# adaLN rows: one VectorE addition with the bias, four column matmuls, and four pieces of g1 ahead of q0

**Profile.** One profiled execution on the slowest core, in us unless ns is written; L12 is line 12 of the kernel. 1 busy time (PEld: TensorE's weight loads), 2 busy tenths in 40 slices (PEclk: granted clock), 3 DMA queues, 4 the chain that ended last, 5 costly groups with the idle time before them and its releaser, 6 DMA issues.

```text
span 1001.3 us, 8887 instructions; the slowest of 8 cores (991.7 to 1001.3 us)
## 1 busy us (share of the span) xinstructions
PE 660.0 (66%) x2904; PEld 242.8 (24%) x2904; DVE 266.4 (27%) x416; ACT 156.9 (16%) x348; POOL 178.8 (18%) x161
## 2 busy tenths in 40 slices
PE   0667579799889779978677535555555555455553
PEld 0313054356345432223122201111111111111111
DVE  4100003103041010020211785333333333333334
ACT  0620053111011110110021112111111111111110
POOL 4000000000000000000000325634435344524300
PEclk9966558679999879999869955656676665775665
DMA  8999997999999999999999999999999999999992
GB/s 258 348 335 343 337 324 230 325 344 340 334 341 337 341 347 329 338 343 345 331 341 343 330 338 344 338 335 337 343 332 343 336 340 338 329 339 345 340 331 75
DMA packets 46438, 327.10 MB, mean 327 GB/s; under 512 B 5977, under 2 KB 5977, under 8 KB 6771
## 3 DMA queue, kind: packets, MB, share of 16 engines
q1 hardware_dynamic: 26157, 189.56, 56.2%
q0 software_dynamic: 18560, 134.23, 39.5%
q10 hardware_dynamic: 1676, 2.75, 0.8%
HBM read 325.99 MB, written 0.52 MB: 326 GB/s over the span
## 4 chain that ended last, share of the span: by engine, by line
DMA 66%; PE 22%; SPq 5%; issue 2%; DVE 2%; ACT 1%; POOL 1%; ACTq 0%; DVEq 0%; POOLq 0%
DMA gathered<-peer_v,expert 28%; DMA slot<-w_ada 19%; DMA slot<-w_in 8%; DMA gathered<-peer_u,expert 8%; SPq L394 5%; PE ps L949 4%; PE ps L1018 4%; DMA slot<-w_q 3%; PE ps L1111 3%; PE ps L1238 3%; PE ps L997 2%; PE ps L1100 1%; PE ps L1073 1%; PE ps L971 1%; PE ps L1000 1%
## 5 line engine op out<-in xcount | busy, mean ns | idle before, releaser
L1238 PE MATMUL ps<-gathered,diag 128*64 128x512 f32 x512 | 208.4, 961 | 166.9 <-DMA gathered<-peer_v,expert 166.9
L879 DVE SCALAR_TENSOR_TENSOR gathered<-gathered,u_twice 128x2048 f32<-128x2048 f32 x64 | 146.8, 2294 | 242.0 <-DMA gathered<-peer_u,expert 239.5
L450 POOL DMA_INDIRECT gathered<-peer_u,expert x64 | 89.1, 1392 | 678.2 <-DVEq L871 541.8
L949 PE MATMUL ps<-slot,cond 128*1 128x512 f32 x768 | 129.9, 788 | 97.8 <-DMA slot<-w_ada 97.8
L1238 PEld LDWEIGHTS ps<-gathered,diag 128*64 128x64 f32 x512 | 51.4, 197 | 324.1 <-issue 324.0
L450 POOL DMA_INDIRECT gathered<-peer_v,expert x64 | 78.7, 1230 | 82.1 <-PE ps L1238 45.2
L600 ACT ACTIVATE acts<-dots 128x1 f32<-128x1 f32 x64 | 13.0, 203 | 304.3 <-DVEq L882 304.1
L949 PEld LDWEIGHTS ps<-slot,cond 128*1 128x1 f32 x768 | 15.5, 84 | 183.5 <-issue 182.8
L1018 PE MATMUL ps<-slot,y_t 128*64 128x512 f32 x128 | 33.3, 676 | 14.4 <-DMA slot<-w_out 7.5
L1018 PE MATMUL ps<-slot,u_t 128*64 128x512 f32 x128 | 32.1, 652 | 9.9 <-DMA slot<-w_q 9.9
L997 PE MATMUL ps<-slot,u_own 128*64 128x512 f32 x128 | 32.7, 634 | 3.7 <-DMA slot<-w_in 3.7
(11 more groups left out here) (228 smaller groups left out, 449.6 us busy)
## 6 DMA issues: line engine op xcount, KB each, us to landing
slot<-w_ada SPq DMA_DIRECT2D x96, 1024.0 KB, 22.0
slot<-w_in SPq DMA_DIRECT2D x44, 1024.0 KB, 23.2
slot<-w_out SPq DMA_DIRECT2D x16, 1024.0 KB, 29.7
slot<-w_q SPq DMA_DIRECT2D x16, 1024.0 KB, 30.6
xn<-x_nat SPq DMA_DIRECT2D x4, 1024.0 KB, 13.6
slot<-w_kt SPq DMA_DIRECT2D x4, 1024.0 KB, 15.6
sk_t<-subkeys ACTq DMA_DIRECT2D x1, 1024.0 KB, 11.4
gathered<-peer_u,expert POOLq DMA_INDIRECT x64, 42.1
```

The costliest lines, as they stand in the source:

```text
L450: pool.indirect_dma_start(gathered[s][:, :], None, (pu_d if table == "u" else pv_d)[:, :], bass.IndirectOffsetOnAxis(ap=expert[:, j:j + 1] ...
L879: order.link(dve.scalar_tensor_tensor(gathered[s][:, :], gathered[s][:, :], 1.0, u2_twice[:, :], ALU.mult, ALU.mult, accum_out=dots[:, j:j ...
L949: mm = pe.matmul(ps[32 * c:32 * c + 1, ADA_BANK, :], cond[:, k:k + 1], w[:, c, :], start=k == 0, stop=k == KD - 1)
L1238: mm = pe.matmul(outs[c], diag[:, j % DIAGS, :], gathered[s][:, c * CH:(c + 1) * CH], start=j == 0, stop=j == PICKS - 1)
```

**Timings so far.**

- median of 3 runs: 1003.29 us (1001.45 to 1004.63)
- the profiled execution: 1002.83 us; span of its slowest core 1001.3 us (all cores 991.7 to 1001.3)
- TensorE busy: 660.0 us (66%)
- VectorE, ScalarE, GpSimd busy: 266.4, 156.9, 178.8 us
- read from HBM: 325.99 MB, 326 GB/s over the span
- chain that ended last: DMA 66%, PE 22%, SPq (SyncE's queue) 5%, issue 2%, DVE 2%, ACT 1%, POOL 1%

**Reference program.**

```python
mod = silu(c) @ W_ada + b_ada                      # (1, 2048) @ (2048, 12288)
sh1, sc1, g1, sh2, sc2, g2 = split(mod, 6)
u = LN(x) * (1 + sc1) + sh1
gb, gc, hin, q, k, v, o, gates = split(u @ w_in + b_in)
y = concat(gb * conv3(gc * hin), sigmoid(o) * headnorm(mLSTM_bidir(q, k, v, gates))) @ w_out
x = LN(alpha * x + g1 * y) * ln1_w + ln1_b
u = LN(x) * (1 + sc2) + sh2
# PEER: 8 heads, top 16 of 128 x 128 experts each, rows of peer_u and peer_v gathered
x = LN(alpha * x + g2 * PEER(u)) * ln2_w + ln2_b
```

**Patch.** The product of a W_ada piece is made with weights padded from 1 to 32 columns (`cond_pad`, 31 of them zero), so that PSUM bank 7 is written on all 128 partitions. The biases move to partitions 0, 32, 64 and 96 of `mods`, and VectorE makes the row by one addition of the bank and `mods` in place of ScalarE's four copies. `ada_columns` picks four partitions at once (`ident[:, 0:P:32]`), so that 4 matmuls of 4 output columns each stand for 16 of one column; the readers of the columns reorder them. `sel` goes, and `gate_sum` moves to another place in SBUF. In LOADS and on TensorE four of g1's 16 pieces stand ahead of q0, and the other 12 are spread over the 8 key tiles.

```diff
--- before.py
+++ after.py
@@ -68,12 +68,19 @@
     return [(c, q) for q in range(PARTS) for c in chunks]
 
 
+EARLY = 4
+
+
+def g1_pieces(i):
+
+    return EARLY + i * (KD - EARLY) // (KD // 2), EARLY + (i + 1) * (KD - EARLY) // (KD // 2)
+
+
 def key_loads():
-    return [load for i in range(KD // 2) for load in
-            ([("kt", i // 2)] if i % 2 == 0 else []) + ada_loads("g1", 2 * i, 2 * i + 2)]
-
-
-LOADS = (ada_loads("sc1") + ada_loads("sh1") + chunk_loads("q0") + key_loads() + ada_loads("sc2") + pair_loads("o0", "o1")
+    return [load for i in range(KD // 2) for load in ([("kt", i // 2)] if i % 2 == 0 else []) + ada_loads("g1", *g1_pieces(i))]
+
+
+LOADS = (ada_loads("sc1") + ada_loads("sh1") + ada_loads("g1", 0, EARLY) + chunk_loads("q0") + key_loads() + ada_loads("sc2") + pair_loads("o0", "o1")
          + ada_loads("sh2") + pair_loads("v0", "v1") + quad_loads("hin0", "hin1", "gc0", "gc1") + pair_loads("gb0", "gb1")
          + pair_loads("out0", "out2") + pair_loads("out1", "out3") + ada_loads("g2", 0, 8) + pair_loads("wq0", "wq2")
          + pair_loads("wq1", "wq3") + ada_loads("g2", 8))
@@ -253,7 +260,7 @@
         sk_t = at("sk_t", [P, 2 * PH, NK], PR)
 
         mods = at("mods", [P, 7, CH], V)
-        sel, gate_sum = at("sel", [P, NC, OWN], V + 14 * KB), at("gate_sum", [P, P], V + 15 * KB)
+        cond_pad, gate_sum = at("cond_pad", [P, KD, 32], V + 14 * KB), at("gate_sum", [P, P], GT)
         u2_twice = at("u2_twice", [P, D], V)
         x_halo = at("x_halo_sb", [HALO, D], V + 24 * KB)
         q_tok = at("q_tok", [P, CH // 2], GT + 14 * KB)
@@ -406,14 +413,13 @@
             order.mark(pool.memset(ones[:, :], 1.0))
             order.mark(pool.memset(mods[:, :, :], 0.0))
             order.mark(pool.memset(u_own[:, :, HALO:UOWN], 0.0))
-            order.mark(pool.memset(sel[:, :, :], 0.0))
+            order.mark(pool.memset(cond_pad[:, :, :], 0.0))
             order.mark(pool.memset(gate_sum[:, :], 0.0))
             order.mark(pool.memset(b_gate[:, :], 0.0))
             order.mark(pool.memset(fold[:, :], 0.0))
             order.settle()
             pool.sem_inc(mods_clear, 1)
             for c in range(NC):
-                order.link(pool.memset(sel[32 * c:32 * c + 2, c, :], 1.0))
                 order.link(pool.affine_select(out=gate_sum[:, :].rearrange("p (g m) -> p g m", m=32)[:, :, 0:HEADS],
                                               in_=gate_sum[:, :].rearrange("p (g m) -> p g m", m=32)[:, :, 0:HEADS],
                                               compare_op=ALU.not_equal, fill=1.0, base=-32 * c,
@@ -461,7 +467,7 @@
                 act.dma_start(dst, src).then_inc(small_in, 16)
             act.wait_ge(mods_clear, 1)
             for c in range(NC):
-                act.dma_start(mods[32 * c + 1:32 * c + 2, 0:6, :], b_ada_d[c:c + 1]).then_inc(mods_in, 16)
+                act.dma_start(mods[32 * c:32 * c + 1, 0:6, :], b_ada_d[c:c + 1]).then_inc(mods_in, 16)
                 act.dma_start(mods[32 * c:32 * c + 4, 6, :], ln_d[c]).then_inc(mods_in, 16)
 
             def ready(name):
@@ -473,14 +479,6 @@
                 order.link(act.activation(dst, src, func, **more))
                 act.sem_inc(bank_free[BANK[name]], 1)
                 act.sem_inc(sem_kept, 1)
-
-            def ada_row(v):
-                act.wait_ge(ada_done, ADA.index(v) + 1)
-                for c in range(NC):
-                    order.mark(act.activation(mods[32 * c:32 * c + 1, ADA.index(v), :], ps[32 * c:32 * c + 1, ADA_BANK, :],
-                                              ACT.Copy))
-                order.settle()
-                act.sem_inc(row_made[v], 1)
 
             def root(n, width, rows=P):
                 act.wait_ge(sqrt_asked, n)
@@ -501,8 +499,6 @@
                 n = min(6, KD - 6 * i)
                 copied(f"halo{i}", halo_kept, u_own[:, 6 * i:6 * i + n, 0:HALO],
                        bank(f"halo{i}")[:, 0:n * HALO].rearrange("p (k t) -> p k t", t=HALO))
-            ada_row("sc1")
-            ada_row("sh1")
             act.wait_ge(mod_cols, 2)
             for k in range(KD):
                 act.activation(u_t[:, k, :], u_t[:, k, :], ACT.Identity, scale=sc1_c[:, k:k + 1],
@@ -523,12 +519,10 @@
                 if i == 5:
                     act.wait_ge(gate_step, 2)
                     act.activation(g_b[:, :, :], g_b[:, :, :], ACT.Exp, scale=-1.0).then_inc(gate_act, 1)
-            ada_row("g1")
             for name, dst in (("own_m", m_own), ("own_e", em_own)):
                 copied(name, own_kept, dst[:, :, :], bank(name).rearrange("p (d n) -> p d n", d=2))
             act.wait_ge(d_made, 1)
             act.activation(p_w[:, :, :, :], p_w[:, :, :, :], ACT.Exp, scale=-1.0).then_inc(e_made, 1)
-            ada_row("sc2")
             copied("o", og_made, og[:, :], bank("o"), ACT.Sigmoid)
             act.wait_ge(pn_made, 1)
             act.dma_start(x1[:, :], x_own_d).then_inc(x_own_in, 16)
@@ -544,7 +538,6 @@
                 order.settle()
                 act.sem_inc(bank_free[BANK[f"pu{i}"]], 1)
                 act.sem_inc(pux_kept, 1)
-            ada_row("sh2")
             root(2, 2)
 
             def kept_row(name, sem_kept, row, func=ACT.Copy, **more):
@@ -604,8 +597,6 @@
                     n = GATHER[("v", j - DIAGS)]
                     act.wait_ge(gather_free[n % G_SLOTS], n // G_SLOTS + 1)
                 act.activation(diag[:, j % DIAGS, :], pair[:, :], ACT.Copy, scale=wgt[:, j:j + 1]).then_inc(diag_made, 1)
-                if j == ROW_PICK:
-                    ada_row("g2")
                 if 0 < j - ROW_PICK - ROW_LAG <= 2:
                     i = j - ROW_PICK - ROW_LAG - 1
                     copied(f"g2r{i}", row_kept["g2"], g2_row[:, i * CH:(i + 1) * CH], bank(f"g2r{i}"))
@@ -628,6 +619,12 @@
                                   ).then_inc(sqrt_asked, 1)
                 dve.wait_ge(sqrt_made, n)
                 order.link(dve.reciprocal(rstd[0:rows, 0:width], rstd[0:rows, 0:width]))
+
+            def ada_row(v):
+                dve.wait_ge(mods_in, 16 * 2 * NC)
+                dve.wait_ge(ada_done, ADA.index(v) + 1)
+                row = mods[:, ADA.index(v), :]
+                dve.tensor_tensor(row, ps[:, ADA_BANK, :], row, ALU.add).then_inc(row_made[v], 1)
 
             def folded_root(n, asked):
 
@@ -647,7 +644,8 @@
                 order.mark(dve.bn_aggr(mv[0:rows, n, :], stat[0:rows, n, :, :]))
 
             dve.wait_ge(c_sigd, 1)
-            dve.tensor_tensor(cond[:, :], cond[:, :], c_raw[:, :], ALU.mult).then_inc(cond_made, 1)
+            dve.wait_ge(mods_clear, 1)
+            dve.tensor_tensor(cond_pad[:, :, 0], cond[:, :], c_raw[:, :], ALU.mult).then_inc(cond_made, 1)
 
             order.mark(dve.memset(mv[:, 4, :], 1.0))
             for n in range(NT):
@@ -661,8 +659,12 @@
             dve.wait_ge(b_gate_in, 16 * 4)
             dve.wait_ge(const_made, 1)
 
+            def column(name):
+                return bank(name)[:, 0:KD].rearrange("p (b c) -> p c b", c=NC)
+
+            ada_row("sc1")
             ready("sc1")
-            order.link(dve.tensor_scalar(sc1_c[:, :], bank("sc1")[:, 0:KD], 1.0, None, ALU.add))
+            order.link(dve.tensor_scalar(sc1_c[:, :].rearrange("p (c b) -> p c b", c=NC), column("sc1"), 1.0, None, ALU.add))
             dve.sem_inc(bank_free[BANK["sc1"]], 1)
             dve.sem_inc(mod_cols, 1)
             dve.wait_ge(halo_kept, 3)
@@ -671,8 +673,9 @@
             order.mark(dve.tensor_tensor(own_hot[:, :, :], mask[:, :, 0, :], mask[:, :, 1, :], ALU.mult))
             order.settle()
             dve.sem_inc(hot_made, 1)
+            ada_row("sh1")
             ready("sh1")
-            order.link(dve.tensor_copy(sh1_c[:, :], bank("sh1")[:, 0:KD]))
+            order.link(dve.tensor_copy(sh1_c[:, :].rearrange("p (c b) -> p c b", c=NC), column("sh1")))
             dve.sem_inc(bank_free[BANK["sh1"]], 1)
             dve.sem_inc(mod_cols, 1)
             dve.tensor_tensor(u_rows, u_rows, sh1_c[:, :].unsqueeze(2).to_broadcast([P, KD, HALO]),
@@ -703,6 +706,7 @@
             order.link(dve.tensor_tensor(g_b[:, :, :], g_b[:, :, :], g_m[:, :, :], ALU.add))
             dve.sem_inc(gate_step, 1)
             dve.sem_inc(gates_made, 1)
+            ada_row("g1")
 
             ready("cols")
             order.link(dve.tensor_copy(cols[:, :, :, :, :].rearrange("p n q d h -> p (n q d h)"), bank("cols")[:, 0:96]))
@@ -734,6 +738,7 @@
                                              .to_broadcast([P, 2, 2, HT]), ALU.mult))
                 dve.sem_inc(bank_free[BANK[f"s{i}"]], 1)
                 dve.sem_inc(pw_made, 1)
+            ada_row("sc2")
 
             ready("den")
             den = bank("den").rearrange("p (d n) -> p d n", d=2)
@@ -754,6 +759,7 @@
                 for k in (2 * i, 2 * i + 1):
                     dve.scalar_tensor_tensor(pu_t[:, k, :], p_sum[:, :], sh1_c[:, k:k + 1], pu_t[:, k, :],
```

(16 more changed lines are left out.)

**Estimate beforehand.** The kernel was taken as bound by its loads (chain of waits 66% DMA). The stall's 6.2 us and about 1.5 us of partial dips gave 1003.3 - 7.7 = 995.6 us, range 991 to 1000.2.

**Outcome.** Run time went down by 0.58%.

The changed kernel takes 997.58 us (median of 10 runs, 996.43 to 999.4) against 1002.95 us before (10 runs beside it, 1001.0 to 1006.72): ratio 0.9942, 95% interval 0.9927 to 0.9958, so 5.4 us less, 4.2 to 7.3 by the interval. The slowest core of the profiled run, core 4, spans 997.7 us.

The account below looks back on a forecast made before the run.

Parts of the forecast that it names:

- The main cause: Load queue runs dry once, 160 to 165 us, as TensorE frees nothing between sh1's last piece and q0; 6.2 us.
- removed work and moved pieces act through one gap: Between sh1 and the first key tiles: cheaper rows, columns and early g1 pieces together keep the queue from drying; 7.7 us.
- The times of the single steps: From sh1 to the key tiles: addition 0.7 us, g1 pieces until 138.5, q0 ends near 153, first key tiles by 167.
- SyncE's longest wait of 13.5 us: In the kernel before, SyncE waited up to 13.5 us for the first w_kt slot, loads being issued in order.
- The four column matmuls: After sh1's last piece, four matmuls were to take under 1 us where 32 column matmuls took 6.96 us.
- The padded weights: In the W_ada products, the 32-column weights were to cost nothing that could be seen.
- The way to the other side: Between g1 and q0 TensorE stays at half clock, key tiles 3.68 us, stall moves and grows: about 1007 us; slower 0.04.
- The stall's 6.2 us: Bytes missing in 160 to 170 us, worth 6.2 us at 335 GB/s, all to reach the end.
- the partial dips: Loads at 288 to 300 GB/s in 140 to 160 and 170 to 180 us: up to 4 us, about 1.5 counted.

Follow-up runs that it names:

- rows and columns alone: The changed kernel with the four g1 pieces put back behind q0 (EARLY = 0): 996.34 us, ratio 0.9955, 4.7 us less than the kernel before.
- the order alone: The kernel before with four g1 pieces loaded and multiplied ahead of q0, ScalarE's copies and 16 column matmuls kept: 995.15 us, ratio 0.9941.

**Why the prediction was right.**

The forecast was 995.6 us, 7.7 us less than before, in a range of 991 to 1000.2. The kernel took 997.58 us, 5.4 us less (ratio 0.9942, 0.9927 to 0.9958).

**The main cause, shown.** The kernel is bound by its loads, and its load queue ran dry once, around 160 us, because between the last piece of sh1 and the second key tile TensorE freed only the four slots of q0. Loads are issued in order, so once those four were filled again all later loads waited for the slot of the first w_kt piece, which came free at 164.6 us. On core 0 the DMA engines moved 10 GB/s in 160 to 165 us; after the change no 5 us stretch of any core from 140 to 175 us is under 300. Moving the four g1 pieces ahead of q0, with no work saved, made the kernel 5.9 us faster (0.9941). Adding 6.8 us of TensorE time ahead of q0 to the old order cost 6.75 us, and adding 6.8 us (8.66 - 1.84) to the changed kernel cost nothing that can be measured (0.9949 of the kernel before, against 0.9942 without the addition).

**That removed work and moved pieces act through one gap: right in mechanism.** The forecast took both together as one stall to be filled. The cheaper rows and columns alone gave 4.7 us, the order alone 5.9, both 5.4: either nearly suffices, and the second adds nothing that can be measured.

**The times of the single steps: right but for one.** The addition was put at about 0.7 us and took 0.69; the g1 pieces were to be done by 138.5 us and were by 140.7; q0 was to end near 153 and did; the first key tiles by 167, and they freed their slot at 163.7. One reading of the kernel before was off a little: SyncE's longest wait of 13.5 us was put down to the first w_kt slot, whose wait took 12.9; the 13.5 belongs to a later one. The four column matmuls were put under 1 us and took 1.84, at half clock and in eight passes. That cost nothing that can be measured: made five times (8.66 us), they left the time at 0.9949 of the kernel before, as TensorE waited for loads afterwards anyway.

**The padded weights: right.** They were to cost nothing. The weight loads of a W_ada piece take 126 ns on average with 32 columns where those of one column took 84, and at half clock a piece takes 1.93 us of TensorE against 1.89; but loads set the pace, as a piece lands only every 3 us or so.

**The way to the other side: did not come about.** TensorE was to stay at half clock for want of work and shift the stall to the key tiles. It was at half clock from 125 to 135 us and again in 140 to 145, but worked without a break from 140.7 to 147.3 us, and its granted clock was 0.94 in 145 to 150 us and 1.00 from there to 165; the first key tile took 1.90 us. Some later key tiles did run at half clock (3.68 us), with the queue full all the same (334 to 341 GB/s from 170 to 190 us).

**The step that was mis-sized.** "The stall's 6.2 us and about 1.5 us of the partial dips reach the end" gave 7.7; 5.4 did. Part of this is that core 0 alone was read, one of those with the deepest gap: in 160 to 165 us the eight cores moved 10, 0, 334, 62, 359, 69, 64 and 134 GB/s, and cores 2 and 4 had theirs earlier (62 and 107 in 155 to 160 us). By 200 us core 0, the slowest before, had loaded 312 GB/s x 200 us = 62.4 MB, and core 4, the slowest after, 325 x 200 = 65.0; 2.6 MB at 338 GB/s are 7.7 us. By the mean of the eight cores the changed kernel led by 6.8 us (65.8 MB against 63.5). Some of the lead went later. The rows from 200 to 600 us, first of the slowest core before, then of the slowest after:

```profile
200.00:600.00 400.00, 318.04 (x1648) 134.02 (x1644) 90.27 (x233) 49.61 (x90) 12.97 (x12) 0.88 1.00 339
```

```profile
200.00:600.00 400.00, 308.77 (x1612) 130.88 (x1612) 92.39 (x236) 41.85 (x77) 14.52 (x12) 0.89 1.00 337
```

Over all eight cores the means were 338.6 and 337.6 GB/s; 1 GB/s over 400 us is 0.4 MB, or 1.2 us. What takes it is left open: each rate comes from one profile and differs from the next by less than 1%. The other kernels whose queue hardly dipped also gained 1.5 to 2.5 us less than their mean lead at 200 us (the rows and columns alone 6.2 against 4.7, the order alone 8.4 against 5.9, the changed kernel with its columns five times 8.2 against 5.8). That shows no loss on the way, as these leads are counted from a profiled execution that took 1.8 us more than the median which the gains are counted from.

The gain of the slowest core also has two parts. In the executions timed side by side, the order alone brought the mean of the eight cores' spans from 995.24 to 991.15 us (medians over the executions) and the slowest core's from 999.5 to 993.6: 4.1 us are all cores ending earlier, and 1.8 us are the slowest core lying nearer to the rest. The forecast had no term for that.

**What to carry to other kernels.**

In a kernel bound by loads, as this one, time saved on a compute engine counted where the load queue ran dry and not elsewhere. Find the stretches in which GB/s falls and ask which slot's release the next load in order waited for. If a dependent chain must stand between two streams of loads, put pieces that need nothing from that chain ahead of it, so that slots come free while it runs: that alone was worth 5.9 us here, with no work removed. Two remedies for one gap don't add up (4.7 and 5.9 us alone, 5.4 together), so try each by itself and keep the simpler; and read the gap on all cores, not on one.

**What the runs showed of the hardware.**

A core whose neighbour (0 and 1, 2 and 3, and so on) ran dry moved 388 to 413 GB/s in 5 us stretches (cores 2 and 3, the kernel before), and 393 to 442 in single us with the neighbour at 0 to 8, against some 339 with both busy; two cores that ran dry together got nothing back. With sh1's columns made twice in the kernel before, cores 0, 5 and 6 moved 419, 426 and 421 GB/s in 170 to 175 us while their neighbours 1, 4 and 7 moved 205, 210 and 202. Such gaps go with cores that end far apart: in the executions timed side by side the eight cores of the kernel before ended 8.4 us apart (median; 6.5 to 13.1), and with the order alone changed 4.8 us (3.4 to 5.8). With all queues full no core's mean over the 400 us from 200 to 600 us left 337 to 339 GB/s in the changed kernel.

Eight matmul passes of four output columns took 1.84 us at half clock, 230 ns each, against 6.96 us for 32 passes of one column, 218 ns each, and 8.66 us for 40 passes of four columns, 217 each, all with the same 128 columns of weights: by these rows the number of passes sets the time, not the output columns per pass.
